# Latent projections and attention in one block, with the next head's rows made a step earlier and in smaller pieces

### What does this kernel compute?

```python
q = (rmsnorm_2(c_q, q_norm_g) @ w_uq).reshape(B, S, N_HEADS, QK_DIM)
kv = (rmsnorm_2(c_kv, kv_norm_g) @ w_ukv).reshape(B, S, N_HEADS, QK_NOPE + V_DIM)
k_nope, v = kv[..., :QK_NOPE], kv[..., QK_NOPE:]
k = jnp.concatenate([k_nope, k_pe_h], axis=-1)
q = rmsnorm_2(q, qk_q_g)
k = rmsnorm_2(k, qk_k_g)
...
s = jnp.einsum("bqhd,bkhd->bhqk", q[:, s0:e], k[:, :e]).astype(jnp.float32) * scale
p = jax.nn.softmax(jnp.where(mask, s, -jnp.inf), axis=-1).astype(v.dtype)
outs.append(jnp.einsum("bhqk,bkhd->bqhd", p, v[:, :e]))
```

### What does the change do?

The two stages become `latent_attention_stage`, and the DRAM tiles `qT` and `kvT` are gone. The latents stay in SBUF as high and low parts. The query, rotary and key rows of head g are projected in halves of 512 tokens: in the prologue for head 0 and for the keys of head 1, otherwise between the steps of the heads ahead of it. Values are projected with the tokens as rows, four heads at a time, half of the 16 pieces in the prologue and half during heads 0 to 2. ScalarE evicts every piece as a square and as a scaled copy. The sums of the keys' squares come from a product with a matrix of ones, which spreads them over all partitions at once, and the key and query rates are exp(-0.5 ln(.)). The latents' own rates go into these sums and into the eviction of the values. GpSimd has only two loads left. All pieces after the prologue share the bank `pb`, and `take_bank` waits for the piece before to be read. The loads and roundings for the merge stage move into the last head. The diff is cut; what it leaves out of the old two functions is printed above.

```diff
--- before.py
+++ after.py
@@
...
-def latent_stage(nc, latents, w_q, w_kv, qT, kvT, V, C):
-def attention_stage(nc, proj, qT, kvT, trig, out, first_w, hg, ahead, V, C):
+def latent_attention_stage(nc, proj, latents, w_q, w_kv, trig, out, first_w, hg, ahead, places, V, C):
...
+        q_bank = lambda g, f: score[:, 0, fs(f)] if g == 0 else pb[:, :]
+        r_bank = lambda p, f: score[:, 1, fs(f)] if p == 0 else pb[:, :]
+        k_bank = lambda g, f: tr[:, f, :] if g == 0 else pb[:, :]
+        sum_bank = lambda g: ob[:, 0:NQ] if g == 0 else pb[:, 0:NQ]
+        v_bank = lambda j: score[:, 1, 0:HALF] if j < NQ and j % 2 else pb[:, :]
+        every = [(h, b) for h in range(H) for b in range(NQ)]
+        late_v, j = {}, NQ
+        for h in range(H // 2 - 1):
+            for at in (((0, 0), (0, 1)) if h % 2 == 0 else ()) + ((3, 1), (4, 0)):
+                if j < 2 * NQ:
+                    late_v[h, at[0], at[1]] = j
+                    j += 1
...
+            def head_weights(g):
+                if g >= 2:
+                    sp.wait_ge(w_lo_done, g - 1)
+                sp.dma_start(w_raw[:, g % 2, 0, :], w_q[g]).then_inc(w_loaded[g % 2], 16)
+                if g % 2 == 0:
+                    sp.dma_start(w_raw[:, 0, 2, :], w_q[H + g // 2]).then_inc(w_loaded[0], 16)
+                sp.dma_start(w_raw[:, g % 2, 1, :], w_kv[g]).then_inc(w_loaded[g % 2], 16)
...
+            def swap(p):
+                sp.wait_ge(r_evicted, 2 * p + 2)
+                if p:
+                    sp.wait_ge(rotated, p)
+                for r in range(0, P, 64):
+                    sp.dma_start(qs[r:r + 32, :], qrot[r + 32:r + 64, p % 2, :]).then_inc(swapped, 16)
+                    sp.dma_start(qs[r + 32:r + 64, :], qrot[r:r + 32, p % 2, :]).then_inc(swapped, 16)
+            head_weights(0)
...
+                if h + 2 < H:
+                    head_weights(h + 2)
+                if h % 2 and h + 1 < H:
+                    swap((h + 1) // 2)
+                if h:
+                    store(h - 1)
...
+            def add_rotary(g):
+                rows = slice(64 * (g % 2), 64 * (g % 2) + 64)
+                dve.wait_ge(q_squared, 2 * g + 2)
+                dve.wait_ge(r_squared, 2 * (g // 2) + 2)
+                tt(q_sq[rows, :], q_sq[rows, :], qr_sq[rows, :], ALU.add).then_inc(sq_added, 1)
+            def key_sums(g, f):
+                dve.wait_ge(s_made, 2 * g + f + 1)
+                stt(out=k_sq[:, fs(f)], in0=k_bank(g, f), scalar=1.0 / QD, in1=key_mean[:, fs(f)], op0=ALU.mult, op1=ALU.add).then_inc(s_read, 1)
+            def query_mean(g):
+                dve.wait_ge(sums_ready, g + 1)
+                stt(out=q_mean[:, :], in0=sum_bank(g), scalar=1.0 / QD, in1=q_eps[:, :], op0=ALU.mult, op1=ALU.add).then_inc(mean_ready, 1)
+            def rotate_cos(p):
+                dve.wait_ge(swapped, 64 * (p + 1))
+                if p == 0:
+                    dve.wait_ge(trig_loaded, 32)
+                st(tt(qrot[:, p % 2, :], qrot[:, p % 2, :], cos_q[:, :], ALU.mult))
...
+            def scale_keys(g):
+                u = g % 2
+                dve.wait_ge(roots_ready, 2 * g + 1)
+                dve.wait_ge(k_evicted, 2 * g + 2)
+                st(tt(k_g[:, u, :], k_g[:, u, :], k_sq[:, :], ALU.mult))
+            def scale_shared(g):
+                u, rows = g % 2, slice(64 * (g % 2), 64 * (g % 2) + 64)
+                if g >= 2:
+                    dve.wait_ge(score_ready, NQ * (g - 1))
+                st(tt(k_r[rows, u, :], krot[rows, :], k_sq[rows, :], ALU.mult))
                 st.settle()
-                dve.sem_inc(k_half, 1)
+                dve.sem_inc(k_ready, 1)
...
             for n, (h, b) in enumerate(every):
+                g = h + 1
...
+                if g == H:
+                    continue
+                if b == 2:
+                    add_rotary(g)
+                    key_sums(g, 0)
+                if b == 3:
+                    key_sums(g, 1)
+                    query_mean(g)
+                    if g % 2 == 0:
+                        rotate_cos(g // 2)
+                if b == 4 and g % 2 == 0:
+                    rotate_sin(g // 2)
+                if b == 5:
+                    scale_keys(g)
+                    query_scales(g)
+                    if g % 2 == 0:
+                        rotate_sum(g // 2)
+                if b == 6:
+                    scale_shared(g)
+                    if g + 1 < H:
+                        low_weights(g + 1)
...
+            def take_query(g, f):
+                act.wait_ge(q_made, 2 * g + f + 1)
+                if g:
+                    act.wait_ge(sums_ready, g)
+                if g >= 2:
+                    act.wait_ge(score_ready, NQ * (g - 1))
+                nc.scalar.activation(q_sq[:, fs(f)], q_bank(g, f), ACT.Square).then_inc(q_squared, 1)
+                nc.scalar.activation(q_g[:, g % 2, fs(f)], q_bank(g, f), ACT.Copy, scale=col("qg_n")).then_inc(q_evicted, 1)
...
+            def take_key(g, f):
+                act.wait_ge(k_made, 2 * g + f + 1)
+                if g:
+                    act.wait_ge(k_ready, g)
+                if g >= 2:
+                    act.wait_ge(score_ready, NQ * (g - 1))
+                nc.scalar.activation(k_sq[:, fs(f)], k_bank(g, f), ACT.Square).then_inc(k_squared, 1)
+                nc.scalar.activation(k_g[:, g % 2, fs(f)], k_bank(g, f), ACT.Copy, scale=col("kg_n")).then_inc(k_evicted, 1)
...
+            def evict_values(j):
+                i, t = divmod(j, NQ)
+                act.wait_ge(v_made, j + 1)
+                nc.scalar.activation(v_tok[:, 4 * i:4 * i + 4, t * P:(t + 1) * P], v_bank(j).rearrange("p (h d) -> p h d", h=4), ACT.Copy,
+                                     scale=kv_inv[:, t:t + 1]).then_inc(v_copied, 1)
+            def roots(g):
+                act.wait_ge(s_read, 2 * g + 2)
+                nc.scalar.activation(k_sq[:, :], k_sq[:, :], ACT.Ln).then_inc(logs_ready, 1)
+                act.wait_ge(mean_ready, g + 1)
+                nc.scalar.activation(q_root[:, :], q_mean[:, :], ACT.Ln).then_inc(logs_ready, 1)
+                act.wait_ge(logs_ready, 2 * g + 2)
+                nc.scalar.activation(k_sq[:, :], k_sq[:, :], ACT.Exp, scale=-0.5).then_inc(roots_ready, 1)
+                if g:
+                    act.wait_ge(scales_ready, g)
+                nc.scalar.activation(q_inv[:, :], q_root[:, :], ACT.Exp, scale=-0.5).then_inc(roots_ready, 1)
...
-                    value_half(h + 1, b - 6)
+                g = h + 1
                 probs(h, b)
+                if b == 0 and g < H:
+                    take_key(g, 1)
+                if b == 1 and g < H and g % 2 == 0:
+                    take_rotary(g // 2, 1)
+                if b == 2 and g < H:
+                    take_query(g, 1)
+                if b == 4 and g < H:
+                    roots(g)
+                if b and (h, b - 1, 1) in late_v:
+                    evict_values(late_v[h, b - 1, 1])
                 if n >= 1:
                     copies(*every[n - 1])
+                if b == 0 and g < H and g % 2 == 0:
+                    take_rotary(g // 2, 0)
+                if b == 1 and g < H:
+                    take_query(g, 0)
+                if b == 5 and g + 1 < H:
+                    high_weights(g + 1)
+                if b == 7 and g + 1 < H:
+                    take_key(g + 1, 0)
+                if g == H and 2 <= b < 6:
+                    m = b - 2
+                    act.wait_ge(ahead_loaded[m], 16)
+                    nc.scalar.copy(to_split[m][2], to_split[m][1]).then_inc(ahead_hi, 1)
+                if (h, b, 0) in late_v:
+                    evict_values(late_v[h, b, 0])
...
+            last = [lambda: None]
+            def take_bank(release):
+                last[0]()
+                last[0] = release
+            def query(g, f):
+                if g:
+                    take_bank(lambda: pe.wait_ge(q_evicted, 2 * g + f + 1))
+                    pe.wait_ge(w_lo_done, g + 1)
+                for k in range(KT):
+                    ks = slice(k * P, (k + 1) * P)
+                    mm = split_matmuls(pe, q_bank(g, f), w_hi[:, g % 2, 0, ks], w_lo[:, g % 2, 0, ks], x_hi[:, k, fs(f)], x_lo[:, k, fs(f)],
+                                       k == 0, k == KT - 1)
+                mm.then_inc(q_made, 1)
...
+            def value(j):
+                i, t = divmod(j, NQ)
+                if i == 0:
+                    if j >= 2:
+                        pe.wait_ge(v_copied, j - 1)
+                    if j == NQ - 1:
+                        last[0] = lambda: pe.wait_ge(v_copied, NQ)
+                else:
+                    take_bank(lambda: pe.wait_ge(v_copied, j + 1))
+                pe.wait_ge(wv_lo_done, i + 1)
+                for k in range(KT):
+                    at, ks = slice(t * P, (t + 1) * P), slice(k * P, (k + 1) * P)
```

(238 more changed lines are left out.)

410 lines of the change are left out of this document (90 added, 320 removed).

### What does the profiler show before the change?

How to read it: one execution, slowest core, us unless ns; L and a number is a source line. 1 busy time by engine, 2 the same in 40 slices (tenths; PEclk the granted TensorE clock), 3 DMA queues, 4 the chain that set the end, 5 groups by cost and what they waited for, 6 DMA issues and landing times. The chain is left out here.

```text
span 3433.7 us, 46925 instructions
## 1 busy us (share of the span) xinstructions
PE 3110.6 (91%) x19834; PEld 2298.8 (67%) x19834; DVE 1596.9 (47%) x2296; ACT 933.3 (27%) x1344; POOL 379.9 (11%) x397
## 2 busy tenths in 40 slices
PE   7999789979999999999999989688989987888876
PEld 6778578868788888887777777466668753333322
DVE  5657444554666356644444545566544342111113
ACT  5333322232322222323333321233332211000000
POOL 0221011220000000000000000433101001111110
PEclk9999899999999999999999989799999998999997
DMA  3332341214333433344222244311155457999998
GB/s 127 117 129 99 127 129 52 64 51 155 101 98 97 148 112 98 100 141 134 80 74 86 74 147 172 124 64 62 41 193 168 171 202 317 423 424 423 424 391 334
DMA packets 148137, 555.46 MB, mean 162 GB/s; under 512 B 20336, under 2 KB 52272, under 8 KB 128856
## 3 DMA queue, kind: packets, MB, share of 16 engines
q1 hardware_dynamic: 109888, 440.95, 34.7%
q0 software_dynamic: 32912, 100.21, 7.9%
q10 hardware_dynamic: 5128, 11.30, 0.9%
HBM read 467.28 MB, written 105.02 MB: 167 GB/s over the span
## 5 line engine op out<-in xcount | busy, mean ns | idle before, releaser
L1388 ACT CAST have_w_hi<-have_w_raw 128x1024 fp32r<-128x1024 f32 (+1 forms) x144 | 147.9, 1027 | 478.9 <-PE ff_acc L55 475.9
L53 PE MATMUL ff_acc<-have_x_hi,have_w_hi 128*128 128x512 f32 x704 | 274.5, 390 | 2.0 <-DVE have_w_lo L1526 2.0
L55 PE MATMUL ff_acc<-have_x_hi,have_w_lo 128*128 128x512 f32 x704 | 274.0, 389 | 0.0
L54 PE MATMUL ff_acc<-have_x_lo,have_w_hi 128*128 128x512 f32 x704 | 273.9, 389 | 0.0
L1526 DVE TENSOR_TENSOR have_w_lo<-have_w_raw,have_w_hi 128x1024 fp32r<-128x1024 f32 (+1 forms) x144 | 171.8, 1193 | 149.5 <-ACT have_w_hi L1388 148.6
L53 PE MATMUL in_acc<-in_x_hi,in_w_hi 128*128 128x512 f32 x432 | 175.0, 405 | 17.4 <-DVE in_x_lo L1210 15.4
L3506 DVE TENSOR_TENSOR ex_h<-ex_ap,ex_s 128x256 f32<-128x256 f32 x34 | 14.4, 425 | 339.9 <-ACT ex_s L3472 339.9
L55 PE MATMUL in_acc<-in_x_hi,in_w_lo 128*128 128x512 f32 x432 | 169.3, 392 | 0.0
L54 PE MATMUL in_acc<-in_x_lo,in_w_hi 128*128 128x512 f32 x432 | 169.2, 392 | 0.0
L53 PE MATMUL ff_acc<-ff_rest,have_w_hi 128*128 128x512 f32 x416 | 164.5, 395 | 0.0
L55 PE MATMUL ff_acc<-ff_rest,have_w_lo 128*128 128x512 f32 x416 | 164.1, 394 | 0.0
(11 more groups left out here) (621 smaller groups left out, 6695.9 us busy)
## 6 DMA issues: line engine op xcount, KB each, us to landing
wide_b_lo<-in_w SPq DMA_DIRECT2D x24, 2048.0 KB, 39.4
wide_a_lo<-in_ew SPq DMA_DIRECT2D x48, 1024.0 KB, 37.7
wide_a_hi<-in_w SPq DMA_DIRECT2D x24, 2048.0 KB, 39.7
have_w_raw<-in_w_up SPq DMA_DIRECT2D x88, 512.0 KB, 3.5
wide_b_hi<-in_w SPq DMA_DIRECT2D x20, 2048.0 KB, 36.8
wide_w<-in_ew SPq DMA_DIRECT2D x20, 1024.0 KB, 38.3
have_w_raw<-in_w_in SPq DMA_DIRECT2D x37, 512.0 KB, 3.6
have_w_raw<-in_w_down SPq DMA_DIRECT2D x32, 512.0 KB, 3.6
```

Source lines behind the costliest of these rows:

```text
L53: pe.matmul(out, w_hi, x_hi, start=first, stop=False)
L54: pe.matmul(out, w_hi, x_lo, start=False, stop=False)
L55: return pe.matmul(out, w_lo, x_hi, start=False, stop=last)
L1388: nc.scalar.copy(w_hi[:, j % 3, 0:width], w_raw[:, j % 2, 0:width]).then_inc(w_hi_done, 1)
```

### How long did it take before?

| what | value |
|---|---|
| time, median of 3 runs | 3436.45 us (3432.38 to 3443.22) |
| the profiled execution: its own time / its span | 3435.33 us / 3433.7 us |
| TensorE matmul busy | 3110.6 us, 91% of the span |
| VectorE / ScalarE / GpSimd busy | 1596.9 / 933.3 / 379.9 us |
| first and last matmul of the latent tiles | 2046.4 to 2141.4 us |
| first and last score matmul | 2182.5 to 2497.9 us |

### What did the forecast say?

The prediction took TensorE to set the pace where the change acts. It summed -87 us for the latent stage and the way through DRAM and +20 us for the attention steps to -67 us: 3369 us, range 3335 to 3402 us.

### Did it help?

Change in run time: -1.4%.

The changed kernel takes 3394.33 us (median of 4 runs, 3391.99 to 3398.41) against 3439.84 us for the kernel before in the same comparison (4 runs). The ratio is 0.9862 with a 95% interval of 0.9837 to 0.9887. The profiled execution took 3391.99 us, with a span of 3390.2 us, against 3433.7 us before.

The account below looks back on a forecast made before the run.

Parts of the forecast that it names:

- The border: Between latent stage and attention: 137 us taken away, a prologue of 50 us in their place, giving -87 us.
- The matmuls moved: Into the attention steps: some 240 of 336 matmuls land there at 0.24 us each, +58 us.
- half of the work to be absorbed: +20 us: In the attention steps: net TensorE work about +40 us, half taken in by a stretch whose engine idles 36 us.
- the moved work: In the attention steps: net TensorE work of about +40 us, after key column sums and value turning go.
- The chain through VectorE: In the attention steps: ScalarE waits 153.5 us for the biases; this chain gets shorter; no separate size given.
- The other side: Single bank in the steps: about 63 hand-overs cost 75 us, none of 40 us absorbed; +28, 3464 us; slower 0.03.
- the GpSimd term: In the steps: GpSimd and VectorE disturb each other, and GpSimd falls silent; no separate size given.

### Why was the prediction right in direction and too large?

The main cause of the measured outcome is GpSimd's silence during the attention steps, the stretch from the first to the last score product: what GpSimd did there slowed VectorE, and the steps waited for VectorE. With 104.5 us of GpSimd work put back into the changed kernel it took 3437.65 us, 0.9996 of the kernel before; the steps grew by 39.0 us, and VectorE was busy for 40 us more with the same instructions. The kernel before, relieved of 74 of its 94.9 us of GpSimd work in the steps and of nothing else, became 27.5 us shorter there and took 3418.8 us against 3444.0 us (ratio 0.9879 to 0.996). Both come to 0.37 us of the steps for each us of GpSimd work. All else that the change does nearly cancels out: the border between the stages became 91.5 us shorter, and with GpSimd at work in both kernels the steps with the projections were 83 us longer.

- *The border.* The prediction expected 87 us from taking away the latent stage and the way through DRAM, with a prologue of 50 us in their place. The first score came 60.0 us after the last projection of the stage ahead instead of 151.5 us, which is 91.5 us less. This step was right.
- *The matmuls moved.* It counted 240 matmuls between the steps, +58 us. The program has 246 between the first and the last score, some 57 us at the 0.23 us from one start to the next in the prologue. This was right as well.
- *The step that failed* was "half of the work to be absorbed: +20 us" for the attention steps. They grew by 44.0 us: TensorE's busy time by 30 us, and its idle time, which was to take work in, from 32 to 46 us. Two terms were mis-sized. GpSimd's silence was used only as a reason for absorption, 20 us; by the load put back it is worth 39 us. And the moved work was put at about 40 us net; with GpSimd at work in both kernels the steps grew from 315.4 to 398.4 us, that is 83 us (with 104.5 us of GpSimd work against 94.9 us, so by an estimate of 0.37 us for each, 4 of them are its own).
- *Why the pieces cost more than their matmuls.* With the eight late value pieces moved into the prologue, the steps lost 3.2 us a piece and the prologue gained 1.4 us, about the matmuls alone. All pieces in the steps share one PSUM bank, and TensorE stood in front of it for 33 us in the changed kernel until ScalarE or VectorE had read the last piece. The chain through VectorE did get shorter, as forecast: TensorE's waits for the softmax (for scores to be read and probabilities to be normalised) fell from 32 to 4 us. The bank took their place. With two of three products left out of the pieces, 38 us of matmuls, the steps lost only 15.6 us, while the waits at the bank grew from 33 to 47 us. With ScalarE's squares of the pieces left out, these waits fell to 24 us and the steps by 9.8 us in one profile, though the median stayed at 3393.89 us.
- *The other side.* The prediction's way to a slower kernel was this wait, with 75 us (its 63 hand-overs of two evictions of 0.58 us come to 73 us). It came true in part, about 33 us in TensorE's waits.

The total was 3394 us where 3369 us was forecast, within the range of 3335 to 3402 us, and in part by luck: the moved work came out about 43 us dearer, and GpSimd's silence 19 us better than the absorption that it was to bring, so that the two misses partly offset each other. The prediction had read the sign of the GpSimd term rightly in two widths of one operation, 1521 ns for 384 columns and 554 ns for 640. That it was worth pricing also stood in the trace of the kernel before: all of TensorE's 32 us of waits in the steps were for probabilities, 16.2 us for ScalarE, which itself waited 150 us for VectorE, and 16.0 us for VectorE.

How VectorE is slowed agrees with the Trainium skill, GPSIMD Engine Reference, section Specifications, by which GpSimd's SBUF interfaces are shared with VectorE and contention arises for VectorE instructions in a two-port mode or with two SBUF inputs. Here, with GpSimd's work put back, the one-column product of two SBUF inputs went from 159 to 325 ns on average, and the 512-column product with one input in PSUM stayed at 688 and 689 ns. The normalisation, with one tensor as input, slowed too (256 columns from 353 to 1236 ns); no row shows its mode.

Of the 83 us, 43 us are TensorE's busy time (283.1 to 325.7 us) and 40 us its idle time (32.3 to 72.7 us); with the load put back its waits at the bank alone are 51 us. What was not settled is how much of this is the hand-over itself and how much ScalarE's added work ahead of it; the savings of the three runs that took a part away (products, squares, value pieces) overlap and can't be added up. Every stretch is from one profiled execution.

### What carries over to other kernels?

When work moves between engines, price what the engine that falls silent did to its neighbours; a small operation that is slow at one size and quick at a larger one was the sign here, and a kernel with that engine's work left out is a cheap test. Work moved into "idle" time is not free where it must pass through one buffer that another busy engine empties: count hand-overs, not only matmuls. The value pieces were cheaper in the prologue, where two buffers take turns and no softmax runs (1.4 us against 3.2 us); which of the two made it so, no run separates.

### What did the runs show of the hardware?

A VectorE instruction that GpSimd slows seems to wait until a GpSimd instruction has ended. In the changed kernel with GpSimd's work put back (start, duration):

```profile
2168.80 5.84 POOL L2443 TENSOR_TENSOR at_wv_raw<-at_cos_q 128x1024 f32<-128x1024 f32 x3 [17.03 <-PE at_score L2846]
...
2172.84 1.96 DVE L2539 TENSOR_SCALAR at_pr<-at_pr,at_rinv 128x256 f32<-128x256 f32 x1
```

The normalisation of 256 columns, 0.35 us without GpSimd, began at 2172.84 us and ended at 2174.80 us; the GpSimd instruction ended at 2174.64 us. A one-column product of 1.47 us ended at 2344.91 us, where the first of two GpSimd instructions, at half of their 4.77 us from 2342.53 us, ended too. These are single cases. If they are typical, the price depends on what VectorE happens to start while GpSimd works, which fits that 384 columns were slow in the kernel before, and 256 and 896 columns with the load put back.

A logarithm and an exponent one after the other cost two table loads here. In the steps there were 7 before the logarithm and 7 before the exponent, of 1283 ns each, 18 us of ScalarE:

```profile
L2649 ACT ACT_TABLE_LOAD x7 | 9.0, 1283 | 0.1
L2653 ACT ACT_TABLE_LOAD x7 | 9.0, 1283 | 0.1
```

The Trainium skill, ScalarE: Activation LUTs, section "Table sets: the hidden batching unit", names a set that holds both functions, so that the pair needs one load. The trace does not agree in the number of loads, and for this kernel the measurement decides; why it is two, no run shows. In the kernel before, a square root and an exponent took 7 and 8 loads of 1283 ns in the steps.

TensorE's clock fell after one of the waits for the bank. In this view by stretches of the changed kernel the granted clock is the third number from the end:

```profile
2124.00:2128.00 4.00, 3.78 (x14) 2.15 (x12) 1.89 (x6) 1.96 (x3) 0.00 (x0) 1.00 0.00 0
2128.00:2132.50 4.50, 0.00 (x0) 0.00 (x0) 0.00 (x0) 4.46 (x7) 0.00 (x0) 1.00 0.00 0
2132.50:2136.00 3.50, 3.44 (x10) 2.78 (x11) 0.00 (x0) 0.01 (x1) 0.00 (x0) 0.52 0.00 0
2136.00:2140.00 4.00, 4.00 (x19) 2.46 (x18) 2.95 (x7) 1.86 (x3) 0.00 (x0) 0.99 0.00 0
```

After 4.5 us without a matmul it stood at 0.52, about the lower level of 1.2 GHz, for the next 3.5 us, and then at 0.99, the level of 2.4 GHz. So this hand-over was paid twice. With the late value pieces moved into the prologue the mean clock of the steps was 0.99 instead of 0.97.
